# Gate rows of an mLSTM loaded spread over the partitions, the minimum on ScalarE, and mask and scores moved ahead of the denominators

## The diff under test

The input gate rows are stored to device memory by ScalarE's queue, and each step's rows (4 heads of 128 values) are loaded by SyncE's queue, repeated over all 128 partitions, into one of six buffers. The two exponentials read that buffer in place of the PSUM bank, and TensorE's "bc" products are gone. The minimum with zero of (row + column) becomes a Relu of (-row - column) on ScalarE, and the exponential after it has scale -1. VectorE's "seg" is gone, and its mask and scores of step s+1 now stand ahead of the denominators of step s, where they stood behind them and behind the output's sum.

```diff
                     load_slabs(sp, done[0] + NS)
+                    if gates is not None and lead is None:
+                        gates.sync(sp)
...
-        i_cols = small[:, 272:272 + N4]
-        G = named("gate_logs", "gate_turned", "gate_kinds", "gate_plain", "gate_rows", "gate_cols", "gate_rp", "gate_sum")
+        rp_neg = small[:, 272:272 + N4]
+        gate_rows = nc.dram_tensor("gate_rows", (4, 2, TOK), F32, kind="Internal").ap()
+        NR = 6
+        row_loaded = [tally(f"rows_loaded{b}") for b in range(NR // 2)]
+        rows_at = free0 + 512
+        assert rows_at + NR * 512 <= 24576 and at_vb + KT * TOK <= rows_at + (NR - 2) * 512
+        row_in = [big[:, rows_at + b * 512:rows_at + (b + 1) * 512].rearrange("p (h n) -> p h n", h=4)
+                  for b in (NR - 2, NR - 1, *range(NR - 2))]
+        order_of = [[4, 5, 0, 1, 2, 3], [5, 4, 3, 2, 1, 0]]
+        order_m = [(d, order_of[d][k], k) for k in range(NCH) for d in range(2)]
+
+        def load_rows(sp, s):
+            d, c, _ = order_m[s]
+            sp.dma_start(row_in[s % NR], gate_rows[:, d, c * CH:(c + 1) * CH].partition_broadcast(P))\
+              .then_inc(row_loaded[s // 2 % (NR // 2)].sem, 16)
...
-                            for i, row in enumerate((row_m, row_b, row_i)):
+                            for i, row in enumerate((row_m, row_b)):
                                 pe.transpose(ps[:, 4, i * N4 + o:i * N4 + o + 4], row[:, d, cut], ident[0:4, 0:4])
                     self.sig(pe.matmul(ps[:, 4, 3 * N4:4 * N4], ones[0:4, :], ends.rearrange("p d c h -> p (d c h)"),
                                        start=True, stop=True), "gate_cols")
+
+            def sync(self, sp):
+                self.wait(sp, "row_stored", 16)
+                for s in range(2):
+                    load_rows(sp, s)
...
                 elif (n, m) == (6, 0):
+                    self.wait(act, "gate_rows", 1)
+                    act.dma_start(gate_rows, row_i).then_inc(G["row_stored"].sem, 16)
                     self.wait(act, "gate_plain", 3)
...
                 self.wait(dve, "gate_cols", 1)
+                self.wait(dve, "row_stored", 16)
                 self.sig(dve.memset(va[:, :, :, P:P + 1], 1.0), "gate_plain")
                 self.sig(dve.tensor_copy(rp, ps[:, 4, 0:N4]), "gate_rp")
-                dve.tensor_copy(i_cols, ps[:, 4, 2 * N4:3 * N4])
+                dve.tensor_scalar(rp_neg, ps[:, 4, 0:N4], -1.0, None, ALU.mult)
                 self.wait(dve, "gate_rp", 1)
                 self.sig(dve.tensor_tensor(w_all, ps[:, 4, 3 * N4:4 * N4], rp, ALU.add), "gate_sum")
...
+            @block.sync
+            def _(sp):
+                for s in range(2, NR):
+                    load_rows(sp, s)
...
-        def chunk_squares(act, c):
+        def chunk_squares(act, c, junk=None):
             for h in range(4):
-                ins = act.activation(sq_junk[:, h * P:(h + 1) * P], h_tok[:, c, h, :], ACT.Square, accum_out=ssq[:, c, h:h + 1])
+                ins = act.activation(sq_junk[:, h * P:(h + 1) * P] if junk is None else junk[:, h, :], h_tok[:, c, h, :], ACT.Square, accum_out=ssq[:, c, h:h + 1])
             return ins
...
+                for s in range(NR, n_m):
+                    wait(sp, "p_exp", s // 2 * 2 - NR + 4)
+                    load_rows(sp, s)
...
-                    if s >= 2:
-                        wait(pe, "seg", s - 1)
-                        wait(pe, "iw", s - 1)
-                    for h in range(4):
-                        ins = pe.matmul(ps[:, 2 * (s % 2), h * P:(h + 1) * P],
-                                        heads_of(i_cols, d, c)[:, h:h + 1].to_broadcast([P, P]), ident,
-                                        start=True, stop=True)
-                    sig(ins, "bc")
...
-                def seg(s):
-                    d, c, k = order_m[s]
-                    wait(dve, "bc", s + 1)
-                    wait(dve, "iw", s + 1)
-                    if s >= 2:
-                        wait(dve, "p", s - 1)
-                    for h in range(4):
-                        ins = dve.tensor_scalar(pmats[s % 2][:, h, :], ps[:, 2 * (s % 2), h * P:(h + 1) * P],
-                                                heads_of(rp, d, c)[:, h:h + 1], 0.0, ALU.add, ALU.min)
-                    sig(ins, "seg")
...
-                seg(0)
                 masked(0)
                 for s, (d, c, k) in enumerate(order_m):
                     if s + 1 < n_m:
-                        seg(s + 1)
+                        masked(s + 1)
                     num = ps[:, 4:6, 0:258].rearrange("p b (h e) -> p b h e", h=2)
                     den = dens[s % 2]
                     wait(dve, "p", s + 1)
...
                         sig(ins, "h")
-                    if s + 1 < n_m:
-                        masked(s + 1)
                     if s >= n_mem:
                         continue
                     wait(dve, "masked", s + 1)
...
                         wait(act, "h", s + 1)
-                        chunk_squares(act, c)
+                        chunk_squares(act, c, row_in[s % NR])
                         return
...
-                    wait(act, "bc", s + 1)
+                    d, c, _ = order_m[s]
+                    pair = row_loaded[s // 2 % (NR // 2)]
+                    act.wait_ge(pair.sem, pair.at(32 * (s // NR + 1)))
                     if s >= 2:
                         wait(act, "qs", s - 1)
-                    sig(act.activation(iws[s % 2], by_head(ps[:, 2 * (s % 2), :]), ACT.Exp), "iw")
-                    wait(act, "seg", s + 1)
-                    sig(act.activation(wide(pmats[s % 2]), wide(pmats[s % 2]), ACT.Exp), "p_exp")
+                    sig(act.activation(iws[s % 2], row_in[s % NR], ACT.Exp), "iw")
+                    if s >= 2:
+                        wait(act, "p", s - 1)
+                    for h in range(4):
+                        ins = act.activation(pmats[s % 2][:, h, :], row_in[s % NR][:, h, :], ACT.Relu,
+                                             bias=heads_of(rp_neg, d, c)[:, h:h + 1], scale=-1.0)
+                    a_order.step(act, ins)
+                    sig(act.activation(wide(pmats[s % 2]), wide(pmats[s % 2]), ACT.Exp, scale=-1.0), "p_exp")
```

More of the change, by code:

```diff
@@ L207, in program @@
         v_order, a_order, g_order = order("v_order"), order("a_order"), order("g_order")
-        N = {n: tally("norm_" + n) for n in ("sum", "mean", "centered", "sq", "sq_used", "std", "scaled", "out", "hi", "lo", "lo_v", "recip", "spread", "spread_m")}
+        N = {n: tally("norm_" + n) for n in ("sum", "mean", "centered", "sq", "sq_used", "std", "scaled", "out", "hi", "lo", "recip", "spread", "spread_m")}
         FIRST_NORM = {n: tally("first_norm_" + n) for n in N}
@@ L3522, in program @@
         dens = [small[:, 264 + 4 * i:268 + 4 * i] for i in range(2)]
-        i_cols = small[:, 272:272 + N4]
-        G = named("gate_logs", "gate_turned", "gate_kinds", "gate_plain", "gate_rows", "gate_cols", "gate_rp", "gate_sum")
+        rp_neg = small[:, 272:272 + N4]
[12 more added lines that the diff above has]
+              .then_inc(row_loaded[s // 2 % (NR // 2)].sem, 16)
+        G = named("row_stored", "gate_logs", "gate_turned", "gate_kinds", "gate_plain", "gate_rows", "gate_cols", "gate_rp", "gate_sum")
         class Gates:
@@ L3670, in close @@
             def close(self):
-                for name, n in (("gate_logs", 1), ("gate_turned", 8), ("gate_kinds", 8), ("gate_plain", 3), ("gate_rows", 1),
+                for name, n in (("row_stored", 16), ("gate_logs", 1), ("gate_turned", 8), ("gate_kinds", 8), ("gate_plain", 3), ("gate_rows", 1),
                                 ("gate_cols", 1), ("gate_rp", 1), ("gate_sum", 1)):
@@ L3722, in program @@
         used[0] = free0
-        part(4 * TOK, "p (k n) -> p k n", k=4)
         wide = lambda b: b.rearrange("p h n -> p (h n)")
@@ L3731, in program @@
         h_tok = hT[:, 0:4, :].rearrange("p t n -> p (t n)").rearrange("p (c h e) -> p c h e", c=NCH, h=4)
-        order_m = [(d, order_of[d][k], k) for k in range(NCH) for d in range(2)]
         seen = [any(x[1] == c for x in order_m[:s]) for s, (_, c, _) in enumerate(order_m)]
@@ L3736, in program, with _ @@
         n_mem = n_m - 2
-        def chunk_squares(act, c):
+        def chunk_squares(act, c, junk=None):
             for h in range(4):
-                ins = act.activation(sq_junk[:, h * P:(h + 1) * P], h_tok[:, c, h, :], ACT.Square, accum_out=ssq[:, c, h:h + 1])
+                ins = act.activation(sq_junk[:, h * P:(h + 1) * P] if junk is None else junk[:, h, :], h_tok[:, c, h, :], ACT.Square, accum_out=ssq[:, c, h:h + 1])
             return ins
-        R = named("bc", "cols", "seg", "p_exp", "p", "m", "qs", "kw", "mem", "h", "iw", "rd", "masked", "swapped", "out_v")
+        R = named("cols", "p_exp", "p", "m", "qs", "kw", "mem", "h", "iw", "rd", "masked", "swapped", "out_v")
         with nc.Block() as block:
+            @block.sync
+            def _(sp):
```

(3 more changed lines are left out.)

## The computation

```python
def step(carry, inp):                     # one chunk of 128 tokens, one direction, 4 heads
    c_mat, n_vec, m = carry
    qc, kc, vc, ic, fc = inp
    bcum = jnp.cumsum(fc, axis=-1)
    d_log = jnp.where(lower, bcum[..., :, None] - bcum[..., None, :] + ic[..., None, :], -jnp.inf)
    inter_log = bcum + m[..., None]
    m_t = jnp.maximum(inter_log, jnp.max(d_log, axis=-1))
    inter_w = jnp.exp(inter_log - m_t)
    s = jnp.einsum('bhtd,bhsd->bhts', qc, kc) * jnp.exp(d_log - m_t[..., None])
    num = inter_w[..., None] * jnp.einsum('bhtd,bhde->bhte', qc, c_mat) + jnp.einsum('bhts,bhse->bhte', s, vc)
    den = inter_w * jnp.einsum('bhtd,bhd->bht', qc, n_vec) + jnp.sum(s, axis=-1)
    h = num / jnp.maximum(jnp.abs(den), jnp.exp(-m_t))[..., None]
    ...
    c_new = carry_w[..., None, None] * c_mat + jnp.einsum('bhs,bhsd,bhse->bhde', w, kc, vc)
    n_new = carry_w[..., None] * n_vec + jnp.einsum('bhs,bhsd->bhd', w, kc)
    return (c_new, n_new, m_new), h
```

## The kernel as it stood

| | |
|---|---|
| median of 3 executions | 2406.17 us (2405.64 to 2407.56) |
| the profiled execution, time | 2404.93 us |
| the profiled execution, span | 2402.9 us |
| mean granted TensorE clock | 0.98 |
| PE busy | 2294.7 us (95%) |
| DVE busy | 1256.2 us (52%) |
| ACT busy | 802.1 us (33%) |
| POOL busy | 971.3 us (40%) |

### One profiled run, no edit

One profiled execution on the slowest core, in us unless ns is written; L12 is line 12 of the kernel. 1 busy time (PEld: TensorE's weight loads), 2 busy tenths in 40 slices (PEclk: granted clock), 3 DMA queues, 4 the chain that ended last, 5 costly groups with the idle time before them and its releaser, 6 DMA issues. The chain is left out here.

```text
span 2402.9 us, 34322 instructions
## 1 busy us (share of the span) xinstructions
PE 2294.7 (95%) x14079; PEld 1901.2 (79%) x14079; DVE 1256.2 (52%) x2102; ACT 802.1 (33%) x1406; POOL 971.3 (40%) x639
## 2 busy tenths in 40 slices
PE   6999989999998999988999999999999998999999
PEld 5876757778776789965888888888886787888887
DVE  3647468756646660679155695755349651411111
ACT  4434353332325312456132121211143463322222
POOL 1336325555552222326234352534422123645653
PEclk8999989999999999989999999999999999999999
DMA  8335235535543111000111434343112002323321
GB/s 272 108 101 181 88 106 185 170 115 162 171 145 116 36 53 61 29 1 1 53 54 53 141 106 141 105 141 106 53 62 71 19 1 71 105 88 106 103 77 47
DMA packets 227577, 228.31 MB, mean 95 GB/s; under 512 B 7439, under 2 KB 225507, under 8 KB 227427
## 3 DMA queue, kind: packets, MB, share of 16 engines
q1 hardware_dynamic: 227091, 226.09, 29.4%
q10 hardware_dynamic: 336, 0.11, 0.0%
HBM read 224.08 MB, written 2.10 MB: 94 GB/s over the span
## 5 line engine op out<-in xcount | busy, mean ns | idle before, releaser
L1628 POOL TENSOR_TENSOR w_lo<-ring,w_hi 128x1024 fp32r<-128x1024 f32 x124 | 303.8, 2453 | 353.8 <-ACT w_hi L1622 353.8
L2598 DVE SCALAR_TENSOR_TENSOR xT<-ps,mods,xT 128x512 f32<-128x512 f32 (+1 forms) x160 | 107.7, 682 | 464.7 <-PE ps L1703 430.2
L1622 ACT ACTIVATE w_hi<-ring 128x1024 fp32r<-128x1024 f32 x124 | 130.7, 1058 | 490.9 <-PE ps L1703 490.9
L1701 PE MATMUL ps<-hidden_hi,w_hi 128*128 128x512 f32 (+1 forms) x768 | 272.6, 355 | 0.6 <-POOL hidden_lo L2986 0.6
L2889 DVE SCALAR_TENSOR_TENSOR ffn_sums<-ps,cols,ffn_sums 128x441 f32<-128x441 f32 (+2 forms) x352 | 214.9, 687 | 109.4 <-ACT ffn_sums L2808 109.4
L1702 PE MATMUL ps<-hidden_lo,w_hi 128*128 128x512 f32 (+1 forms) x768 | 272.0, 354 | 0.0
L1703 PE MATMUL ps<-hidden_hi,w_lo 128*128 128x512 f32 (+1 forms) x768 | 271.7, 354 | 0.0
L1701 PE MATMUL ps<-h_hi,w_hi 128*128 128x512 f32 (+1 forms) x720 | 255.5, 355 | 0.0
L1702 PE MATMUL ps<-h_lo,w_hi 128*128 128x512 f32 (+1 forms) x720 | 255.0, 354 | 0.0
L1703 PE MATMUL ps<-h_hi,w_lo 128*128 128x512 f32 (+1 forms) x720 | 254.7, 354 | 0.0
L2831 POOL TENSOR_TENSOR ffn_w_lo<-ring,ffn_w_hi 128x1024 fp32r<-128x1024 f32 (+2 forms) x76 | 161.7, 2129 | 215.9 <-ACT ffn_w_hi L2781 215.9
(11 more groups left out here) (477 smaller groups left out, 5192.0 us busy)
## 6 DMA issues: line engine op xcount, KB each, us to landing
ring<-in_mlp_w SPq DMA_DIRECT2D x64, 1024.0 KB, 5.4
ring<-in_ada_w SPq DMA_DIRECT2D x48, 1024.0 KB, 5.4
ring<-in_w_ada SPq DMA_DIRECT2D x24, 1024.0 KB, 5.3
ring<-in_ffn_w_up SPq DMA_DIRECT2D x22, 1024.0 KB, 5.2
ring<-in_ab_w_in SPq DMA_DIRECT2D x11, 1024.0 KB, 5.3
ring<-in_ffn_w_down SPq DMA_DIRECT2D x12, 768.0 KB, 4.7
ring<-in_w_in SPq DMA_DIRECT2D x8, 1024.0 KB, 8.8
ring<-in_c_w_in SPq DMA_DIRECT2D x6, 1024.0 KB, 5.0
```

The costliest lines, as they stand in the source:

```text
L1622: act.activation(w_hi[m][:, 0:x["kt"], :], ring[:, x["n"] % NS, 0:x["kt"], m * P:(m + 1) * P], ACT.Copy).then_inc(SW["w_hi"].sem, 1)
L1628: pool.tensor_tensor(w_lo[m][:, 0:x["kt"], :], ring[:, x["n"] % NS, 0:x["kt"], m * P:(m + 1) * P], w_hi[m][:, 0:x["kt"], :].bitcast(F32), ...
L1701: pe.matmul(o, w_hi[m][:, k, :], h, start=(k == 0), stop=False)
L2598: return nc.vector.scalar_tensor_tensor(x, bank, column_of(gates, t * 2 + 2 * gate + r), x, ALU.mult, ALU.add)
```

## Forecast, written ahead of the run

Bound by a loop through ScalarE's and VectorE's queues: ten turns 59.3 us and a last near 3.6, together 63 against some 52 before, 11 more, +1 at the first step: 2418 us, range 2408 to 2425.

## Measured

Change in run time: +0.69%.

| | median | against the kernel before |
|---|---|---|
| before (same chip and job) | 2406.86 us (2405.64 to 2410.46) | |
| changed | 2423.91 us (2423.12 to 2426.97) | 1.0069, 95% interval 1.0057 to 1.0082: slower by some 17 us |

A forecast was written before the change was run, and what follows sets the result against it.

The forecast's parts named there:

- ten turns: mLSTM steps, one denominator group to the next: six at about 5.45 us, four at 6.65, together 59.3 us.
- a closed loop between the two queues: mLSTM steps: ScalarE outputs s-1 before exponentials of s+1; VectorE masks s+1 from those, then does denominators of s.
- The last turn: End of the mLSTM steps, with no mask in it: 0.6, 1.15 and TensorE's products, near 3.6 us.
- the base: The kernel before, over the same mLSTM steps: some 52 us, set against 63 us for the changed kernel.
- The way in: Before the first step: gate row loads cost a microsecond or two, the broadcast product no longer precedes it; together +1 us.
- The way out: From the last denominators to the attention's first product; the forecast had no term for it.
- the way to the other side: mLSTM steps: if the loop did not bind, VectorE's 1.15 us a step would come back, about 2393 us; faster had chance 0.07.

## Looking back

### Why the prediction was right, and where its sums were off

The main cause of the slowdown is the order of VectorE's queue: the mask and scores of step s+1 ahead of the denominators of step s. ScalarE gives out step s-1 (it copies the output or takes its squares, and waits for that step's denominators to do so) before it makes the exponentials of s+1, so with the new order each denominator group waits for the one before through ScalarE. With nothing but the order changed in the kernel before, the time rose from 2408.77 to 2421.52 us, and ten turns from one denominator group to the next took 62.17 us against 47.59; with the old order put back into the changed kernel it fell to 2407.44 us, and the turns to 45.19 us. The changed kernel itself has 62.46 us there and stands at 2423.91 us against 2406.86 for the kernel before.

Point by point:

- The forecast was 2418 us (2408 to 2425), slower; 2423.91 us was measured, near the upper end of the range. The direction and the mechanism, a closed loop between the two queues, were right; of the loss, 12 us were forecast and 17.05 measured.
- The loop. The forecast put a turn, from one denominator group to the next, at 5.45 us after a step with a new chunk and 6.65 us after one that adds to a chunk. Measured: 5.79 us for six turns of the first kind, and 7.10, 7.09, 6.76 and 6.75 us for the four of the second, with waits on both sides in every step. With ScalarE's squares taken out of the loop (made one step later), exactly the second kind became shorter: 4.68, 4.05, 5.55 and 4.05 us. The mechanism stood; ten turns were set at 59.3 us and took 62.46.
- What the turns were short of. The mask (VectorE's multiplication by the triangular matrix) was put at the 0.69 us that it took in the kernel before. In the changed kernel its median is 1.04 us, because it now starts while GpSimd's key scaling runs (last section): eight of ten masks in these turns, 0.35 us each, 2.8 us of the 3.2. Two smaller errors nearly cancel in a turn of the first kind: the Relu passes took 1.28 us and not the estimated 1.1, but the output's copies and the first exponential overlap what stands behind them, by 0.13 and 0.11 us.
- The last turn, and the base. The forecast put the last turn at 3.6 us and counted 52 us for all eleven turns of the kernel before. Both were too low. The turn took 5.80 us in the changed kernel, with TensorE's granted clock at its half level (products of 0.64 us where they take 0.39 at full clock). The 52 us were eleven intervals between clamping passes, which end before the last turn; that turn reaches to 1042.07 us, took 6.82 us, and runs at the half level too. By windows (us; busy time and instructions of PE, PEld, DVE, ACT, POOL; granted TensorE clock; DMA share; GB/s), the kernel before first, then the changed one:

```profile
1040.00:1042.00 2.00, 2.00 (x10) 1.73 (x9) 0.00 (x0) 2.00 (x4) 0.00 (x0) 0.51 0.00 0
1058.00:1060.00 2.00, 2.00 (x10) 1.74 (x9) 0.00 (x0) 1.99 (x3) 0.00 (x0) 0.50 0.00 0
```

  The two errors, 2.2 us in the turn and 2.4 us in the base, nearly cancel, which is luck. All eleven turns went from 54.41 to 68.26 us, 13.9 us more where 11 were forecast.
- The way in. The forecast had +1 us: the rows' loads would hold the first step back by a microsecond or two, and the broadcast product that no longer precedes it would give some of that back. It is +2.7 us, and not by the landing: issuing the first two loads holds the projection's block open for 1.2 us longer (TensorE idles 2.02 us in place of 0.84), and the transposes behind it run partly at the lower clock. By windows of the changed kernel (us; busy time and instructions of PE, PEld, DVE, ACT, POOL; granted TensorE clock; DMA share; GB/s):

```profile
970.00:976.00 6.00, 6.00 (x38) 5.35 (x37) 0.00 (x0) 0.60 (x1) 0.00 (x0) 1.00 0.01 3
976.00:980.00 4.00, 1.98 (x14) 1.81 (x14) 1.36 (x2) 0.49 (x2) 1.58 (x3) 0.88 0.57 190
980.00:985.00 5.00, 4.17 (x27) 3.96 (x26) 2.08 (x3) 2.62 (x6) 0.77 (x3) 0.75 1.03 290
```

  The clock was 1.00 in the same windows of the kernel before, and the thirty transposes took 3.47 us there against 5.14. With those two loads moved to the next block TensorE idled 0.84 us again, the clock was 1.00 and the transposes took 3.47 us, but the steps did not begin earlier: issuing six loads then held that block. The new order adds 1.0 us of its own, since the mask of the second step stands ahead of the first denominators (15.34 us from the last slab's issue to those in the changed kernel, 14.32 with the old order put back); the rest of the change in these steps, where the broadcast product is gone, gave back about as much, which no run shows by itself.
- The way out, which the forecast put at nothing: 1.0 us more. The block ends with ScalarE's last sigmoids and table loads; they begin 3.77 us ahead of the last denominators in the kernel before and 2.76 us ahead in the changed one. Last turn and way out together are the same in both (9.18 and 9.17 us).
- Together the stretch from the issue of the projection's last weight slab to the first product of the attention grew by 17.6 us: 2.7 on the way in, 14.9 in ten turns, less 1.0 in the last, 1.0 on the way out. The medians differ by nearly as much (17.05 us). The forecast had 12 us; the 5.6 us that it lacked are 3.2 in the ten turns, 1.7 on the way in and 1.0 on the way out, less some 0.2 by the last turn and the base.
- The forecast called VectorE packed in the steps, so that the work taken from it counts, and named as the way to the other side that 1.15 us a step would come back if the loop did not bind. The runs show less: the gain is not lost to the order alone. With the old order back, ten turns are just 2.4 us shorter than before, not 11.5: a turn then ends with TensorE's products behind the scores, and VectorE idles 1.1 us in it. The figure of 2393 us, which the forecast gave for that case, was reached with neither order.

### What to carry to other kernels

Before an operation is moved ahead in one engine's queue, follow what it waits for through the other engines' queues: if any of them first gives out something that needs the operation that was overtaken, the move closes a loop, and a pipeline of two engines becomes a relay. Sum the loop from the rows, one turn from an operation to its next instance; it is a better forecast than the busy time taken away. The test is cheap: the old kernel with the new order alone, and the new kernel with the old order.

An engine with little to do in a block can still hold its end back, as SyncE did with loads that take it 0.6 to 0.9 us each to issue (1.2 us for two, 5.56 us for six).

### What the runs showed of the hardware

VectorE's mask multiplication, both inputs in SBUF, takes 0.69 us alone and 1.04 us when it meets GpSimd's multiplication. The two in the changed kernel's timeline:

```profile
1008.27 1.05 POOL L3915 TENSOR_TENSOR big<-big,small 128x512 f32<-128x512 f32 x1
...
1008.83 1.03 DVE L3827 TENSOR_TENSOR hT<-hT,mats 128x512 f32<-128x512 f32 x1 [2.67 <-ACT hT L3892]
```

GpSimd's ran from 1008.27 to 1009.32 us, and the mask, from 1008.83, ended at 1009.86: 0.54 us behind it. In all eight steps of this kind within the ten turns the mask ended 0.54 to 0.55 us behind GpSimd's multiplication. One line's instructions, min/median/max ns, of the mask in the changed kernel:

```profile
L3827 DVE TENSOR_TENSOR hT<-hT,mats x12: 692/1044/1049, 986.9 to 1052.9; 128x512 f32<-128x512 f32 x12
```

In the last two steps GpSimd has no keys to scale; there the mask takes 0.69 us, and the turns that hold it are 6.76 and 6.75 us in place of 7.10. The scores' multiplication behind it, with one input in PSUM, is 0.69 us throughout. The Trainium skill, page "SBUF — State Buffer", section "SBUF: two separate sides", says that VectorE operations with two SBUF inputs and GpSimd operations that read SBUF take a shared pair of ports under an exclusive lock, where the later one waits. The trace agrees that the later one, the mask, waits. But it lost 0.34 us and not the whole 0.49 us by which the two overlap: it ended 0.54 us behind the other, less than its own 0.69 us, so some 0.15 us of its time ran during the wait. That a change of order moves an operation under a neighbour of another engine, and lengthens it, was not in the forecast.

Loads of 256 KB each that repeat gate rows over 128 partitions took SyncE 5.56 us to issue for six, with a median of 4.7 us from issue to landing.

In the stretch of the steps the mean granted clock fell from 1.00 (988 to 1035 us) to 0.89 (992 to 1054 us), with TensorE busy 42.37 of 62 us in place of 45.14 of 47 us. With the old order put back it was 1.00, with TensorE busy 38.06 of 45 us. In the changed kernel's loop the slower products lie off the path (the denominators follow the scores on VectorE without idle time, and do not wait for TensorE), so this cost nothing between the steps. With the squares taken out of the loop one turn did pay for it: VectorE waited 1.47 us for products at the half level.
